# Sample attention: cached keys turned by VectorE in 32x32 blocks inside their slot, scores on 32x32 tiles

### What is the reference?

```python
def _moba_sample(q, k_new, v_new, cache_k, cache_v, page_table):
    ...
    qf = q.astype(F32) * dh ** -0.5
    ...
        page_mean = cache_k.astype(F32).mean(axis=2)
        blk_mean = page_mean[page_table[:, :n_full * ppb]].reshape(n, n_full, ppb, h, dh).mean(axis=2)
        blk_score = jnp.einsum('nhtd,nbhd->nhtb', qf, blk_mean)
        _, idx = lax.top_k(blk_score, k_sel)          # 3 of 8 blocks of 256
    ...
        scores.append(jnp.einsum('nhtd,nhtkd->nhtk', qf, ks))
    ...
    s_new = jnp.einsum('nhtd,nhsd->nhts', qf, k_new.astype(F32))
    ...
    p = jax.nn.softmax(jnp.concatenate(scores, axis=-1), axis=-1)
    ...
```

### What does the change do?

VectorE transposes the slot's pages in place with two instructions of 128x2048 numbers per unit, one for each sample; each 32x32 block is turned by itself, so that a block of 32 partitions (two heads) holds in its rows 32 of a head's 64 numbers. TensorE's transposes of the keys and the copies out of PSUM go. The queries are spread into `qz` in the new layout, and the new tokens' keys into `kz`, with 32 copies of 32 partitions in place of 16 of 64, after a memset of 1024 columns instead of 2048. The scores run on 32x32 tiles, 64 matmuls for a unit in two rounds with a wait between them, where it was 32; a slot is freed after its scores. On VectorE `choose_blocks` moves behind the second and third unit's turning, and `take_folded` behind the second's.

```diff
@@ -148,8 +148,8 @@
         probT = [part(arena, SC + 1024 + 512 * i, 512) for i in range(2)]
         ob = part(arena, SC + 2048, NT, 512)
 
-        qz = part(arena, BQ, NSEQ, BH, 32)
-        keyT = [part(arena, XR + 1024 + 2048 * n, 4, 512) for n in range(2)]
+        qz = part(arena, BQ, NSEQ, 2, 2, 32)
+        kz = part(arena, BQ + 1024, 2, 2, NSMP)
         snew = [part(arena, SC + 7680 + 64 * i, 64) for i in range(2)]
         pnewT = part(arena, SC + 7936, 128)
         gseq = [part(arena, SC + 4352, KD, NSMP), part(arena, BQ + 720, KD, NSMP)]
@@ -766,13 +766,6 @@
             for par in range(2):
                 act.wait_ge(sn_out2[par], 32)
 
-            def take_keys(s_, n):
-                for hp in range(2):
-                    act.wait_ge(key_mm, 7 * s_ + 4 * n + (0, 2)[hp] + 1)
-                    if s_:
-                        act.wait_ge(qks, s_)
-                    act.activation(keyT[n][:, hp], ps[hp][:, :], ACT.Copy).then_inc(keyA, 1)
-
             def gate_sigmoid(u):
                 act.wait_ge(ga_mm, u + 1)
                 act.activation(gated[:, u // 2, HALVES[u % 2]], ps[2 * (u % 2)][:, 0:T // 2], ACT.Sigmoid).then_inc(ga_s, 1)
@@ -781,12 +774,12 @@
                 return S[p % 2][:, b // 2].rearrange("p r (i b g) -> p b r i g", b=2, g=2)[:, b % 2]
 
             def take_scores(p, c):
-                act.wait_ge(qks, 4 * p + c + 1)
+                act.wait_ge(qks, 8 * p + 2 * c + 2)
                 for k in range(2):
                     for a in range(2):
                         at = 8 * a + 2 * c + k
-                        act.activation(S[p % 2][:, c, a::2].rearrange("p r (i b g) -> p b g r i", b=2, g=2)[:, k],
-                                       ps[4 + 2 * a + c % 2][:, 0:256].rearrange("p (b g r i) -> p b g r i", r=2, b=2, g=2)[:, k],
+                        act.activation(S[p % 2][:, c].rearrange("p r (i a b g) -> p a b g r i", a=2, b=2, g=2)[:, a, k],
+                                       ps[4 + 2 * k + c % 2][:, 0:256].rearrange("p (g a r i) -> p a g r i", g=2, a=2, r=4)[:, a],
                                        ACT.Copy,
                                        accum_out=bs16[p % 2][:, at:at + 1])
                     act.drain().then_inc(ss_ev, 1)
@@ -808,13 +801,9 @@
                     if p >= 2:
                         act.wait_ge(spv, p - 1)
                     for c in range(4):
-                        take_keys(4 * p + c, 0)
-                        if c:
-                            take_scores(p, c - 1)
-                        take_keys(4 * p + c, 1)
                         if p and c >= 2:
                             exps(p - 1, 4 * c - 8, 4 * c - 4)
-                    take_scores(p, 3)
+                        take_scores(p, c)
                 else:
                     act.wait_ge(nT_mm, p + 1)
                     if p:
@@ -1204,29 +1193,9 @@
                              start=(k == 0), stop=(k == 3))
                 ins.then_inc(pa_mm, 1)
 
-            def turn_keys(p, c):
-                s_ = 4 * p + c
-                if c == 0 and p >= 2:
-                    free_banks(4 * (p - 1))
-                slot, f, _u = where[("k", p, c)]
-                pe.wait_ge(fill[slot], f)
-                keys = ring[slot].rearrange("p (n q c) -> p n q c", n=2, q=4)
-                for n in range(2):
-                    for hp in (0, 2, 1, 3):
-                        if s_ or n:
-                            pe.wait_ge((keyA, keyD)[hp // 2], 4 * s_ + 2 * n + hp % 2 - 1)
-                        for hi in range(2):
-                            for lo in range(2):
-                                ins = TR(ps[hp][:, 256 * lo + hi:256 * lo + 256:2],
-                                         keys[:, n, hp, P * (2 * hi + lo):P * (2 * hi + lo + 1)], ident)
-                        if n == 0 or hp < 3:
-                            ins.then_inc(key_mm, 1)
-                ins.then_inc(used[slot], 1)
-
             def score(p, c):
-                s_ = 4 * p + c
-                pe.wait_ge(keyA, 4 * s_ + 4)
-                pe.wait_ge(keyD, 4 * s_ + 4)
+                s_, slot = 4 * p + c, where[("k", p, c)][0]
+                pe.wait_ge(key_t, 2 * s_ + 2)
                 if s_ >= 2:
                     pe.wait_ge(ss_ev, 2 * (s_ - 1))
                 if c == 0 and p:
@@ -1237,38 +1206,43 @@
                     pe.wait_ge(accA, p - 1)
                 if c == 1 and p >= 2:
                     pe.wait_ge(accD, p - 1)
-                for h4 in range(4):
-                    for a in range(2):
-                        for n in range(2):
-                            for hh in range(2):
-                                h, r0, rr = 4 * hh + h4, 32 * (2 * n + hh), slice(64 * a, 64 * a + 64)
-                                ins = MM(ps[4 + 2 * a + c % 2][r0:r0 + 32, 0:256], qz[rr, 2 * p + n, h, :],
-                                         keyT[n][rr].rearrange("p q (r c) -> p (q r) c", r=2)[:, :, 32 * h:32 * h + 32],
-                                         start=(h4 == 0), stop=(h4 == 3), skip_group_check=True)
-                ins.then_inc(qks, 1)
+                keys = ring[slot].rearrange("p (n q r d j) -> p n q r d j", n=2, q=4, r=8, d=2)
+                for turn in range(2):
+                    if turn:
+                        pe.wait_ge(qks, 2 * s_ + 1)
+                    for hh in range(2):
+                        for dc in range(2):
+                            for n in range(2):
+                                for b in range(4):
+                                    k, rr, r0 = (b + turn) % 2, slice(32 * b, 32 * b + 32), 32 * (2 * n + b // 2)
+                                    ins = MM(ps[4 + 2 * k + c % 2][r0:r0 + 32, 0:256], qz[rr, 2 * p + n, hh, dc, :],
+                                             keys[rr, n, 2 * k:2 * k + 2, :, dc, 16 * hh:16 * hh + 16].rearrange("p q r j -> p (q r) j"),
+                                             start=(turn + hh + dc == 0), stop=(turn + hh + dc == 3), skip_group_check=True)
+                    ins.then_inc(qks, 1)
 
             def key_phase(p):
                 for c in range(4):
-                    turn_keys(p, c)
+                    score(p, c)
+                    pe.wait_ge(qks, 8 * p + 2 * c + 2)
+                    pe.sem_inc(used[where[("k", p, c)][0]], 1)
                     if c == 0 and p >= 2:
                         pe.wait_ge(ss_ev, 8 * p)
                         fold_outputs(ps[5])
-                    score(p, c)
                 pe.wait_ge(ss_ev, 2 * (4 * p + 3))
-                for h4 in range(4):
-                    for n in range(2):
-                        for hh in range(2):
-                            h, r0 = 4 * hh + h4, 32 * (2 * n + hh)
-                            rr = slice(64 * (h % 2), 64 * (h % 2) + 64)
-                            ins = MM(ps[4 + 2 * (h % 2)][r0:r0 + 32, 0:NSMP], qz[rr, 2 * p + n, h, :], kT[rr, h // 2, SEQ:T],
-                                     start=(h4 < 2), stop=(h4 > 1), skip_group_check=True)
+                for hh in range(2):
+                    for dc in range(2):
+                        for n in range(2):
+                            for b in range(4):
+                                rr, r0 = slice(32 * b, 32 * b + 32), 32 * (2 * n + b // 2)
+                                ins = MM(ps[4 + 2 * (b % 2)][r0:r0 + 32, 0:NSMP], qz[rr, 2 * p + n, hh, dc, :], kz[rr, hh, dc, :],
+                                         start=(hh + dc == 0), stop=(hh + dc == 2), skip_group_check=True)
                 ins.then_inc(nw_mm, 1)
 
             def value_phase(p):
                 pe.wait_ge(pn_r, p + 1)
                 pe.wait_ge(ss_ev, min(p + 2, 4) * NBLK)
-                if p == 3:
-                    free_banks(12)
+                if p:
+                    free_banks(4 * p)
                 TR(ps[5][0:64, 0:P], snew[p % 2], ident).then_inc(nT_mm, 1)
                 for c in range(4):
                     for r in range(4):
@@ -1763,12 +1737,14 @@
                     v.drain()
 
             v.wait_ge(qkt_r, 2 * NT)
-            v.memset(arena[:, BQ:BQ + 2048], 0.0)
-            v.drain()
-            for half in range(2):
-                for h in range(BH):
-                    src, dst = slice(64 * (h % 2), 64 * (h % 2) + 64), slice(64 * half, 64 * half + 64)
-                    CP(qz[dst, :, h, 8 * (h % 4):8 * (h % 4) + TS], qT[src, h // 2, SEQ:T].rearrange("p (n t) -> p n t", t=TS))
+            v.memset(arena[:, BQ:BQ + 1024], 0.0)
+            v.drain()
+            for b in range(4):
+                for hh in range(2):
+                    for dc in range(2):
+                        at, src, dst = 8 * ((2 * b + hh) % 4), slice(64 * hh + 32 * dc, 64 * hh + 32 * dc + 32), slice(32 * b, 32 * b + 32)
+                        CP(qz[dst, :, hh, dc, at:at + TS], qT[src, b, SEQ:T].rearrange("p (n t) -> p n t", t=TS))
+                        CP(kz[dst, hh, dc, :], kT[src, b, SEQ:T])
```

(28 more changed lines are left out.)

### What did one profiled run look like?

How to read it: one execution, slowest core, us unless ns; L and a number is a source line. 1 busy time by engine, 2 the same in 40 slices (tenths; PEclk the granted TensorE clock), 3 DMA queues, 4 the chain that set the end, 5 groups by cost and what they waited for, 6 DMA issues and landing times. The chain is left out here.

```text
span 1575.7 us, 39099 instructions
## 1 busy us (share of the span) xinstructions
PE 1435.0 (91%) x16225; PEld 929.3 (59%) x16225; DVE 461.9 (29%) x1045; ACT 385.0 (24%) x933; POOL 275.5 (17%) x352
## 2 busy tenths in 40 slices
PE   3899999977787898899999967999999999999995
PEld 2675555564566676667775554555555555555552
DVE  1102675654574442431112253111111111111113
ACT  3112325431434524440001231111111111111113
POOL 0000323631012000000100001222222222222223
PEclk8899999985899999999999988999999999999997
DMA  9774111123009988886210065999999999999934
GB/s 337 286 267 161 54 54 54 54 81 87 7 14 276 302 302 266 258 281 238 70 54 0 27 278 221 372 383 382 371 359 372 382 389 381 387 395 373 370 150 180
DMA packets 129009, 365.37 MB, mean 232 GB/s; under 512 B 13899, under 2 KB 55117, under 8 KB 119894
## 3 DMA queue, kind: packets, MB, share of 16 engines
q1 hardware_dynamic: 116278, 342.41, 58.7%
q0 software_dynamic: 12640, 21.71, 4.9%
HBM read 358.53 MB, written 22.41 MB: 242 GB/s over the span
## 5 line engine op out<-in xcount | busy, mean ns | idle before, releaser
L1476 PE MATMUL bank<-arena 128*32 128x256 f32 x6336 | 356.5, 381 | 1.3 <-DVE arena L2132 0.8
L1476 PEld LDWEIGHTS bank<-arena 128*32 128x32 f32 x6336 | 203.3, 110 | 136.6 <-issue 3.6
L1496 PE MATMUL bank<-arena 128*32 128x256 f32 x3168 | 184.6, 381 | 0.0
L1021 PE MATMUL bank<-arena 128*128 128x512 f32 x320 | 141.2, 595 | 0.0
L1496 PEld LDWEIGHTS bank<-arena 128*32 128x32 f32 x3168 | 96.2, 110 | 64.4
L606 POOL DMA_INDIRECT y_rows<-arena,cur_s x99 | 98.6, 996 | 76.1 <-issue 47.7
L908 ACT ACTIVATE arena<-bank 128x128 f32<-128x128 f32 x99 | 27.5, 278 | 325.9 <-PE bank L1476 325.9
L2147 DVE COPY arena<-bank 128x128 f32<-128x128 f32 x99 | 28.9, 292 | 257.4 <-PE bank L1484 257.4
L1021 PEld LDWEIGHTS bank<-arena 128*128 128x128 f32 x320 | 59.4, 190 | 68.5 <-issue 67.9
L2141 DVE TENSOR_TENSOR arena<-arena,bank 128x128 f32<-128x128 f32 x99 | 28.1, 284 | 239.1 <-ACT arena L908 239.1
L516 POOL TENSOR_TENSOR arena<-arena 128x512 f32<-128x512 f32 (+1 forms) x28 | 44.2, 1582 | 199.3 <-ACT arena L690 197.9
(11 more groups left out here) (352 smaller groups left out, 1825.7 us busy)
## 6 DMA issues: line engine op xcount, KB each, us to landing
arena<-in_w_gate_dram SPq DMA_DIRECT2D x33, 2048.0 KB, 8.0
arena<-in_w_up_dram SPq DMA_DIRECT2D x33, 2048.0 KB, 13.2
arena<-in_w_down_dram SPq DMA_DIRECT2D x33, 2048.0 KB, 13.2
arena<-in_cache_k_dram SPq DMA_DIRECT2D x128, 256.0 KB, 4.0
arena<-in_cache_v_dram SPq DMA_DIRECT2D x128, 256.0 KB, 3.7
arena<-in_w_ada_dram SPq DMA_DIRECT2D x12, 2048.0 KB, 11.4
arena<-in_w_in_dram SPq DMA_DIRECT2D x9, 2048.0 KB, 9.2
arena<-in_w_in_dram SPq DMA_DIRECT2D x16, 256.0 KB, 5.6
```

The lines of the kernel that those rows point to most:

```text
L1021: ins = MM(ps[in_bank[u]][0:rows(v), :], hT[:, k, v * P:v * P + rows(v)], w[:, k, :], start=(k == 0), stop=(k == KD - 1))
L1476: ins = MM(ps[2 + q % 2][ROWS * m:ROWS * m + ROWS, 0:256], xgT[par][:, k, ROWS * q:ROWS * q + ROWS], w[:, :, k, P * m:P * m + P], start=(k ...
L1496: ins = MM(ps[6 + q % 2][ROWS * m:ROWS * m + ROWS, 0:256], hid[q][:, ROWS * k:ROWS * k + ROWS], w[:, k, DQ * m:DQ * m + DQ], start=(k == 0 ...
```

### How long did it take before?

| | before |
|---|---|
| time, median of 3 runs | 1579.08 us (1578.8 to 1579.78) |
| the profiled execution's own time | 1577.52 us |
| its span | 1575.7 us |
| TensorE (PE) busy | 1435.0 us, 91% |
| weight loads (PEld) busy | 929.3 us, 59% |
| VectorE (DVE) busy | 461.9 us, 29% |
| ScalarE (ACT) busy | 385.0 us, 24% |
| mean granted TensorE clock | 0.957 |
| matmuls that turn keys (L1220), busy | 62.9 us, 512 records |

### What did the forecast say?

VectorE was taken to replace TensorE as pace setter in the key phases; with k0 even and k1 to k3 at +3, +4 and +4 us, the sum was +11 us, giving 1590 us, range 1574 to 1612.

### Faster or slower?

Run time went up by 0.75%.

The changed kernel takes 1590.65 us (median of 4 runs, 1585.01 to 1596.16) against 1578.94 us before (1577.63 to 1579.78): ratio 1.0075, 95% interval 1.0039 to 1.0111, so it is slower by 11.7 us, which is clear of the noise. The profiled execution is the fastest of the four: 1585.01 us, span 1583.2 us against 1575.7 us. TensorE is busy for 1418.4 us (1435.0 before), VectorE for 489.0 (461.9), ScalarE for 349.2 (385.0), and the mean granted clock is 0.948 (0.957).

The account below looks back on a forecast made before the run.

Parts of the forecast that it names:

- VectorE sets the pace in the last three key phases: k1 to k3: VectorE's turnings, choice of blocks and fold wait in a row make a phase some 37 us instead of 33.7.
- 2.3 us for a transpose: VectorE's turning of keys: 2048 columns at one element per cycle take about 2.3 us, so 4.6 us per unit.
- 3.9 us for a unit's scores: TensorE in the key phases: score matmuls double, two times 1.96 us, about 3.9 us per unit.
- some 37 us for a phase: k1 to k3, first turning to value phase: some 37 us instead of the 33.7 us k2 took before.
- The chain to the last scores: k1 to k3 on VectorE: four turnings (18.4 us), choosing blocks (about 8 us) and a fold wait, about 28 us before the last scores.
- what comes from there to the value phase: End of k1 to k3: 4 us of scores, 1 us of new ones, then ScalarE's late exponentials and the normalization.
- +3, +4 and +4 us: The added time forecast for the three key phases k1, k2 and k3.
- The spreading of queries and keys: k0: 16 more copies at 0.35 us, less half a memset, about +4 us on the path, as TensorE waits for it.
- The first two key phases together: k0 comes out even, its faster units offsetting spreading and the first turning; k1 costs +3 us.
- The clock was "in danger": Key phases: TensorE's clock, low after a 5.53 us idle before, is in danger in the new gaps; no size given.
- The way to a faster kernel: VectorE transposes at twice the rate, 1.3 us each: key phase about 27 us, TensorE limits k0, 1557 us; chance of faster 0.22.

### Why was the prediction right in its sum, and where its terms were off?

The forecast was 1590 us, slower by 11 us, and the kernel came to 1590.65 us, slower by 11.7 us. The direction and the engine that now sets the pace were right. That the two numbers agree is luck: the 11 us were forecast for a longer chain of work, and most of what was measured is TensorE's clock, which had no price in the sum.

**The main cause** is that turning the keys moved from TensorE, for which ScalarE and VectorE shared the copies out of PSUM, to VectorE alone, which also chooses the blocks. TensorE then waits 42.7 us for turned keys in the sample phases, and its clock falls where it has so little to do. With the turning nearly left out and every score matmul kept, the third key phase took 24.5 us instead of 37.2, the first matmul of the gates behind the sample phases came at 725.8 us instead of 754.2, and the kernel took 1560.09 us (ratio to the kernel before 0.9874). With two units' turning of each of the last two key phases moved into the value phases before them, where VectorE is nearly idle, it took 1575.77 us (ratio 0.9977), against 1595.14 us for the changed kernel in the same job: the same work with less waiting. (The changed kernel's medians in three jobs were 1590.65, 1595.14 and 1589.1 us, so of this difference some 6 us are not certain.)

The waiting costs twice. In the job where both were measured, the changed kernel was 10.3 us slower than before (1589.1 against 1578.8 us); with TensorE's gaps filled by turnings of the identity, which compute nothing that is used, it was only 3.4 us slower (1582.21 us). So by the medians about 6.9 us are the clock and 3.4 us the longer chain. The traces put still more on the clock: from the last matmuls ahead of the key phases to the first gate matmul it was 278.6 us before, 285.5 us in the fastest run of the changed kernel and 279.7 us with the gaps filled, so that there the chain costs 1.1 us and the clock 5.9 us.

**VectorE sets the pace in the last three key phases: right, but the length was met with the help of the clock.** Forecast were 2.3 us for a transpose, 3.9 us for a unit's scores and some 37 us for a phase; measured were 2.28, 4.03 and 37.2 us for the third and fourth, against 33.7 us before. (The 2.3 us came from one element per cycle; the copy of 512 columns in 0.69 us, named beside it, would have given 2.76 us by its length alone.) With the gaps filled the third took 35.5 us, so of its 3.5 us 1.65 are the clock. The chain to the last scores was sized well (forecast 28 us, measured 29.3 us, and 27.7 us with the gaps filled); what comes from there to the value phase was put at 9 us and took 7.9. The forecast also rounded up: 37 against 33.7 us is 3.3 us for a phase, and +3, +4 and +4 us stood in the sum.

**The spreading of queries and keys would cost 4 us: wrong.** 16 more copies were priced at 0.35 us each, the mean of the 64-partition copies before, 5.6 us in all. After the change the memset and all 32 copies took 7.7 us, against 7.4 us: pairs of 0.18 us came in between the slower ones, and the smaller memset gave back 0.85 us. The first two key phases together, forecast at +3 us, cost 0.4 us (537.42 us at the first value phase against 536.55, of which 0.46 us were there before the change acts), and with the gaps filled they were 2.2 us shorter than before. The first took 27.7 us instead of 29.2, the second 33.0 instead of 31.1.

**The clock was "in danger", and had no price in the sum: that is the term that was missed.** In the fastest run the low clock showed in units of scores, mostly behind a gap (5.54 us instead of 4.03 in the third key phase), and the span was 7.5 us longer than before. In two slower runs (1596.47 and 1597.53 us) it also lay over the start of the first three value phases, 6.5 to 6.6 us instead of 3.84 us for the same matmuls, three times 2.7 us in each. Over such a start the granted clock was 0.80, against 1.00 in the fastest run and 1.00 with the gaps filled. The Trainium skill, "TensorE: Matmul & The Clock Gate", section "What's actually happening", says that "the default state is throttled, and activity releases the throttle". These clocks agree. The sum came out right since a chain forecast at 11 us, of which 1.1 to 3.4 us were there at full clock, made room for the clock.

**The way to a faster kernel** rested on transposes at twice the rate; at 2.28 us each they run at the plain one. Its sum was off as well: 1.3 instead of 2.3 us for eight transposes takes 8 us off the 37, which leaves 29 us for a phase and not 27.

### What carries over to other kernels?

When work moves from TensorE to another engine, add up that engine's work in the phase in its program order, not its mean load: here VectorE was busy for only 31% of the span and still set the length of three phases, while it idled in the value phases beside them. And price the gap that TensorE gets: what it runs after the gap may run at half clock, also in the next phase, so a saving on TensorE that ends in waiting can turn into a loss. Work that is ready early, put where the new engine idles, won back more than the whole loss (1575.77 us, against 1578.63 us for the kernel before in the same job).

### What did the runs show of the hardware that was not expected?

- A gap of 2.38 us was followed by scores at the low clock (5.64 us instead of 4.03), while gaps of 2.7 to 2.8 us at the start of the value phases were followed by full clock in one execution of a kernel and by the low clock in another (L1249 with 1.91 and 3.62 us). In the one trace of the kernel before, gaps of 2.79 us at the same place were followed by full clock; TensorE had had shorter gaps ahead of them there. And with the turning nearly left out, scores took 5.54 us after a gap of 0.55 us, behind 64 records of 16 columns and waits of 0.83 and 0.37 us. So the length of one gap does not tell the clock.
- The times of a kernel with many gaps spread: 1584.29 to 1597.53 us, against 1580.43 to 1585.25 us with the gaps filled, ten runs each. The kernel before spread from 1577.32 to 1586.58 us in the same job, and its runs above 1582 us had a mean granted clock of 0.951 to 0.954, where its five fastest had 0.957 to 0.959; one of 1578.8 us had 0.952 as well.
- Turnings of the identity into an unused bank, which compute nothing that is used, made the changed kernel 6.9 us faster (1582.21 against 1589.1 us).
- 128 records of 32x32 tiles took 4.03 us with their wait between the rounds, about twice the 1.96 us of 64 records on 64x32 tiles: half the rows per tile gave nothing back. In both kernels the matmuls go over eight tiles in turn; that this is the reason was not tested.
- Small VectorE copies of 32 partitions came in pairs of 0.18 and of about 0.5 us, while the 64-partition copies before took 0.35 us on the mean.
